# An expert kernel whose first stage gathers two batches at once from high and low parts of the rows, with two more spare weight slots in the later stages

## What was changed

In the first stage the normed rows are kept as two fp32r tensors, a high part (written by ScalarE) and a low part (the difference, made by VectorE). One pass gathers two batches at once, with 256 columns, from the high and the low part; its second half is placed between the two halves of the up product. In the later stages the gather moves behind the pick. The gated and the hidden rows share one buffer, and the slots' outputs share the place of the memory keys and values, so that this guest slot takes a single load. The later stages get three spare slots instead of one. The load of the final gain waits for the residual instead of the last gather.

```diff
-COLUMNS, SQUARES, KEYS_1, KEYS_2, SPARE = range(RING, RING + 5)
-GUEST_SLOTS = {0: (SPARE, KEYS_2, SQUARES, COLUMNS), 1: (SPARE, KEYS_1, SQUARES, COLUMNS),
-               2: (SPARE, KEYS_1, KEYS_2, SQUARES, COLUMNS)}
-SLOTS = RING + 5
+SPARES = SPARE_1, SPARE_2, SPARE_3 = tuple(range(RING, RING + 3))
+KEYS_1, KEYS_2, SQUARES, COLUMNS = range(RING + 3, RING + 7)
+GUEST_SLOTS = {0: (SPARE_1, KEYS_2, SQUARES, COLUMNS), 1: (*SPARES, KEYS_1, SQUARES, COLUMNS),
+               2: (*SPARES, KEYS_1, KEYS_2, SQUARES, COLUMNS)}
+
+OUT_SLOT = {0: KEYS_2, 1: KEYS_1, 2: KEYS_1}
+SLOTS = RING + 7
...
-            free.append((n, slot))
+            if now is None or slot != OUT_SLOT[now]:
+                free.append((n, slot))
...
-    if slot == COLUMNS or (slot == SPARE and m == 0):
+    if slot in SPARES and m == 0:
+        c.sp.wait_ge(*c.x_added.of("w_out", 0, TT - 1))
+    elif slot == COLUMNS:
         c.sp.wait_ge(*((c.logits, 1) if m == 0 else c.logits2.of(m)))
     elif slot == SQUARES:
         c.sp.wait_ge(*c.mean_sq.of(("ffn", m)))
-    elif slot == SPARE:
+    elif slot in SPARES:
         c.sp.wait_ge(*c.x_added.of("w_o", m, TT - 1))
+        c.sp.wait_ge(*c.valued.of("mem", m, MH - 1))
...
+    scalar_high_rows(c, 0)
+    scalar_high_rows(c, 1)
     c.act.wait_ge(c.logits_in, 1)
     c.act.activation(r.ge[:, :, 0:GROUPS], r.les[:, :, 0:GROUPS], ACT.Exp).then_inc(c.group_exp, 1)
-    scalar_keep_rows(c, 0, 0)
     c.act.wait_ge(c.expert_shift, 1)
     c.act.activation(r.ex[:, :, :], r.ex[:, :, :], ACT.Exp).then_inc(c.expert_exp, 1)
-    scalar_keep_rows(c, 0, 1).then_inc(*c.rows_kept.next(0))
+
+
+def scalar_high_rows(c, t):
+
+    c.act.wait_ge(*c.rstd.of(("ffn", 0)))
+    c.act.activation(c.rows_high[:, t], scaled_source(c.x, t), ACT.Copy,
+                     scale=c.stats[:, 2, t:t + 1]).then_inc(*c.rows_high_in.next(t))
+
+
+def low_rows(c, eng, t):
+
+    eng.wait_ge(*c.rows_high_in.of(t))
+    return eng.scalar_tensor_tensor(out=c.rows_low[:, t], in0=scaled_source(c.x, t), scalar=c.stats[:, 2, t:t + 1],
+                                    in1=c.rows_high[:, t].bitcast(F32), op0=ALU.mult, op1=ALU.subtract)
...
+    low_rows(c, vec, 0)
+    low_rows(c, vec, 1).then_inc(*c.rows_kept.next(0))
...
+    s.wide = m == 0
+    if s.wide:
+
+        s.pick = sb(f"{tag}_pick", [P, 2, TT, 2 * P], stack, F32R)
+        s.slots = sb(f"{tag}_slots", [P, KD, 2 * P], stack)
+        flat = c.xr[:, :, :, :].rearrange("p t k n -> p (t k n)")
+        s.gated = s.hidden = flat[:, 0:FF]
+        s.hiddenT = flat[:, FF:2 * FF].rearrange("p (f n) -> p f n", f=KF)
+
+        s.places = [s.slots[:, :, 0:P], s.slots[:, :, P:2 * P], flat[:, 2 * FF:].rearrange("p (k n) -> p k n", k=KD)]
+    else:
+        s.pick = sb(f"{tag}_pick", [P, 2, TT, P], stack)
+        s.slots = sb(f"{tag}_slots", [P, KD, P], stack)
+        s.gated = s.hidden = sb(f"{tag}_gated", [P, FF], stack)
+        s.hiddenT = sb(f"{tag}_hiddenT", [P, KF, P], stack)
     s.pickT = sb(f"{tag}_pickT", [P, 2, T], stack, F32R)
     s.slot_w = sb(f"{tag}_slot_weight", [P, 2, 1], stack)
...
-    s.y_high = sb(f"{tag}_out_high", [P, D], stack, F32R)
-    s.y_low = sb(f"{tag}_out_low", [P, D], stack, F32R)
-    c.guest[SPARE] = sb(f"{tag}_spare_slot", [P, SLOT], stack)[:, :]
+    s.y_high, s.y_low = c.slots_out[OUT_SLOT[m] - KEYS_1]
+    s.y_load = next(n for n in range(c.weights.first("gate", m, 0, 0), len(c.weights.loads))
+                    if c.weights.slot[n] == OUT_SLOT[m])
+    for slot in SPARES[0:sum(g in SPARES for g in GUEST_SLOTS[m])]:
+        c.guest[slot] = sb(f"{tag}_spare_slot_{slot}", [P, SLOT], stack)[:, :]
...
+def tensor_gather_two(c, s, b, half):
+
+    c.pe.wait_ge(*c.built.of(s.m, 2 * b + 1))
+    for j in (2 * half, 2 * half + 1):
+        if half == 1:
+            c.pe.wait_ge(*c.slots_in.of(s.m, b, j - 2))
+        for k in (2 * j, 2 * j + 1):
+            o = c.psum[:, GATHERED[j % 2], k % 2 * 2 * P:(k % 2 + 1) * 2 * P]
+            for t in range(TT):
+                pick = s.pick[:, b % 2, t, :]
+                mm(c, o, c.rows_high[:, t, k, :], pick, t == 0, False)
+                last = mm(c, o, c.rows_low[:, t, k, :], pick, False, t == TT - 1)
+        last.then_inc(*c.gathered.next(s.m, b, j))
...
     gathered = 0
     for q in range(n + 2):
         if q < n:
-            pe.wait_ge(*c.slots_in.of(m, q, 1))
+            pe.wait_ge(*slots_ready(c, s, q))
             if q >= 1:
                 pe.wait_ge(*c.pick_kept.of(m, q - 1))
-            tensor_halves(c, s, "gate", q, tensor_wide(c, s, GATE, q))
+            for half in range(2):
+                tensor_half(c, s, "gate", q, half, tensor_wide(c, s, GATE, q))
         if q >= 2:
             tensor_scatter(c, s, q - 2)
-        if q + 1 < n:
-            tensor_gather(c, s, q + 1)
+        two = s.wide and q % 2 and q + 1 < n
+        if two:
+            tensor_gather_two(c, s, q // 2 + 1, 0)
             gathered = q + 1
         if 1 <= q <= n:
             pe.wait_ge(*c.hidden_kept.of(m, q - 1))
         if q < n:
-            tensor_halves(c, s, "up", q, tensor_wide(c, s, UP, q))
+            tensor_half(c, s, "up", q, 0, tensor_wide(c, s, UP, q))
+            if two:
+                tensor_gather_two(c, s, q // 2 + 1, 1)
+            tensor_half(c, s, "up", q, 1, tensor_wide(c, s, UP, q))
             pe.wait_ge(*c.silu.of(m, q))
             tensor_pick(c, s, q)
+        if not s.wide and q + 1 < n:
+            tensor_gather(c, s, q + 1)
+            gathered = q + 1
         if 1 <= q <= n:
-            pe.wait_ge(*c.slots_in.of(m, gathered, 1))
+            pe.wait_ge(*slots_ready(c, s, gathered))
             tensor_down(c, s, q - 1)
...
+def vector_gain_two(c, s, b):
+    for j in range(4):
+        c.vec.wait_ge(*c.gathered.of(s.m, b, j))
+        for i in range(2):
+            last = c.vec.tensor_tensor(s.places[(2 * b + i) % 3][:, 2 * j:2 * j + 2, :],
+                                       c.psum[:, GATHERED[j % 2], :].rearrange("p (k i s) -> p k i s", k=2, i=2)[:, :, i, :],
+                                       c.gains[:, s.gain, 2 * j:2 * j + 2].unsqueeze(2).to_broadcast([P, 2, P]), ALU.mult)
+        last.then_inc(*c.slots_in.next(s.m, b, j))
...
+        vector_build_pick(c, s, 1)
+        vector_gain_two(c, s, 0)
+        vector_build_pick(c, s, 2)
+    else:
+        vector_gain(c, s, 0)
+        vector_build_pick(c, s, 1)
+    ahead = 3 if s.wide else 2
...
+        if s.wide and q % 2 and q + 1 < n:
+            vector_gain_two(c, s, q // 2 + 1)
...
+            else:
+                act.wait_ge(c.used, c.weights.used_after[s.y_load])
...
-def last_gather_of(c, m):
-    return c.gathered.of(m, (E1 * C1 if m == 0 else E2 * C2) // P - 1, 1)
-
-
 def scalar_final_rows(c, name):
-    scalar_final_gain(c, name, last_gather_of(c, 0 if name[1] == 0 else L2))
+
+    last = E2 * C2 // P - 1
+    scalar_final_gain(c, name, c.gathered.of(L2, last, 1) if name[1] else c.x_added.of("moe", 0, TT - 1))
```

More of the change, by code:

```diff
@@ L335, in program @@
     c.gain_of = gain_of
-    kv = [sb(f"memory_keys_values_{l}", [P, MH * T + TT * MH * MD]) for l in range(L2)]
+    kv, c.slots_out = [], []
+    for l in range(L2):
+        with ExitStack() as same_place:
+            c.slots_out.append([sb(f"slots_{n}_{l}", [P, D], same_place, F32R) for n in ("out_high", "out_low")])
+        kv.append(sb(f"memory_keys_values_{l}", [P, MH * T + TT * MH * MD]))
     c.kT = [x[:, 0:MH * T].rearrange("p (h n) -> p h n", h=MH) for x in kv]
@@ L349, in program @@
         route_one_memory(c, s1)
+        c.rows_high, c.rows_low = (sb(f"normed_rows_{n}", [P, TT, KD, P], s1, F32R) for n in ("high", "low"))
         tensor_turn_raw(c, ("ffn", 0), (0, 1, 2, 3))
@@ L457, in signals @@
     halves = [(m, q, h) for m, q in each for h in range(2)]
-    c.built, c.gathered, c.slots_in = sig("pick_built", each), sig("slots_gathered", halves), sig("slots_gained", halves)
+    gathers = [(0, b, j) for b in range(E1 * C1 // P // 2) for j in range(4)] + [h for h in halves if h[0]]
+    c.built, c.gathered, c.slots_in = sig("pick_built", each), sig("slots_gathered", gathers), sig("slots_gained", gathers)
+    c.rows_high_in = sig("normed_rows_high", [(t,) for t in range(TT)])
     c.silu, c.hidden_in, c.hidden_turned = sig("gate_silu", each), sig("hidden_made", each), sig("hidden_turned", each)
@@ L1112, in route_one_memory, with place @@
     c.r1 = r
-    r.lg = sb("route_logits", [P, TT, GROUPS + E1], stack)
+    flat, at = c.xr[:, :, :, :].rearrange("p t k n -> p (t k n)"), 0
+    def place(*shape):
+        nonlocal at
+        n = TT * int(np.prod(shape))
+        view = flat[:, at:at + n]
+        at += n
+        if len(shape) == 1:
+            return view.rearrange("p (t a) -> p t a", t=TT)
+        return view.rearrange("p (t a b) -> p t a b", t=TT, a=shape[0])
+    r.lg, r.ge, r.gsel, r.les = (place(n) for n in (GROUPS + E1, 8, 8, 8))
+    r.top, r.idxf, r.one_hot, r.c8 = (place(2, 8) for _ in range(4))
```

(94 more changed lines are left out.)

6 lines of the change are left out of this document (1 added, 5 removed).

## The computation

```python
for e in range(N_EXPERTS):                      # first block, 32 experts
    act = jax.nn.silu(t @ w1[e]) * (t @ w3[e])  # 1024 x 512 each
    out = out + combine[:, e:e + 1] * (act @ w2[e])
...
gate, idx = lax.top_k(jnp.swapaxes(affinity, 1, 2), cap)   # second block, 16 experts, cap = 32
x_in = jax.vmap(lambda hb, ib: hb[ib])(h, idx)
a = jnp.einsum('becd,edf->becf', x_in, w_gate)
u = jnp.einsum('becd,edf->becf', x_in, w_up)
y = jnp.einsum('becf,efd->becd', jax.nn.silu(a) * u, w_down)
```

## The kernel as it stood

| | before |
|---|---|
| median of 3 runs | 1439.41 us (1436.11 to 1440.61) |
| the profiled execution | 1435.44 us, its span 1434.1 us |
| PE busy | 1250.7 us (87%) |
| DVE busy | 388.5 us (27%) |
| ACT busy | 215.2 us (15%) |
| read from HBM | 460.49 MB, 322 GB/s over the span |
| chain of waits | PE 37%, issue 33%, DMA 20%, DVE 4% |

### One profiled run, no edit

One profiled execution on the slowest core, in us unless ns is written; L12 is line 12 of the kernel. 1 busy time (PEld: TensorE's weight loads), 2 busy tenths in 40 slices (PEclk: granted clock), 3 DMA queues, 4 the chain that ended last, 5 costly groups with the idle time before them and its releaser, 6 DMA issues.

```text
span 1434.1 us, 16002 instructions
## 1 busy us (share of the span) xinstructions
PE 1250.7 (87%) x6660; PEld 671.2 (47%) x6660; DVE 388.5 (27%) x979; ACT 215.2 (15%) x467; POOL 66.0 (5%) x119
## 2 busy tenths in 40 slices
PE   6999999999999999989999886756699999956755
PEld 5886644454445445355666552311246566412111
DVE  1792412111211211122652431000046333210002
ACT  3022200100100010022340210000015222000001
POOL 0000000000000000000320100000013210000000
PEclk9999999999999999999999998777799999987687
DMA  8954589999999999998404279999994135899995
GB/s 271 392 202 144 205 335 422 420 422 420 421 421 421 421 421 421 421 388 328 161 12 136 92 302 421 422 420 422 414 397 183 59 117 197 329 422 421 421 421 237
DMA packets 89350, 462.63 MB, mean 323 GB/s; under 512 B 13578, under 2 KB 15804, under 8 KB 39612
## 3 DMA queue, kind: packets, MB, share of 16 engines
q1 hardware_dynamic: 88988, 460.52, 80.3%
q10 hardware_dynamic: 288, 1.05, 0.2%
HBM read 460.49 MB, written 1.05 MB: 322 GB/s over the span
## 4 chain that ended last, share of the span: by engine, by line
PE 37%; issue 33%; DMA 20%; DVE 4%; ACT 2%; SPq 2%; POOL 1%; ACTq 0%; POOLq 0%; DVEq 0%
PE psum L614 35%; DMA weight_ring<-w_gate 6%; DMA weight_ring<-w_up 5%; DMA moe_spare_slot<-w_down 4%; DMA weight_ring<-w_down 4%; DMA moe_spare_slot<-w_up 2%; SPq L550 2%; PE psum L1776 1%; ACT columns L744 1%; PE psum L694 1%; POOL l_head_stats L2320 1%; ACT normed_rows L2244 0%; ACTq L1637 0%; PE psum L724 0%; DVE r_affinityT L2612 0%
## 5 line engine op out<-in xcount | busy, mean ns | idle before, releaser
L614 PE MATMUL psum<-weight_ring,moe_slots 128*32 128x512 f32 (+1 forms) x1728 | 312.7, 652 | 52.0 <-DMA weight_ring<-w_gate 25.8
L614 PE MATMUL psum<-weight_ring,moe_hiddenT 128*64 128x512 f32 (+1 forms) x768 | 163.5, 706 | 49.6 <-DMA weight_ring<-w_down 41.9
L614 PEld LDWEIGHTS psum<-weight_ring,moe_slots 128*32 128x32 f32 (+1 forms) x1728 | 91.6, 131 | 238.0 <-issue 232.9
L614 PE MATMUL psum<-weight_ring,columns 128*128 128x512 f32 (+2 forms) x416 | 149.3, 516 | 0.7 <-ACT columns L744 0.7
L614 PE MATMUL psum<-columns,weight_ring 128*128 128x256 f32 x576 | 127.2, 382 | 3.8 <-ACT columns L744 3.8
L614 PEld LDWEIGHTS psum<-columns,weight_ring 128*128 128x128 f32 x576 | 110.0, 192 | 19.5 <-issue 2.5
L1480 ACT ACTIVATE moe_out_high<-psum,moe_slot_weight 128x512 fp32r<-128x512 f32 x48 | 33.0, 687 | 547.0 <-PE psum L614 547.0
L614 PEld LDWEIGHTS psum<-weight_ring,moe_hiddenT 128*64 128x64 f32 (+1 forms) x768 | 46.8, 141 | 145.0 <-issue 144.8
L614 PEld LDWEIGHTS psum<-weight_ring,columns 128*128 128x128 f32 x416 | 75.0, 190 | 69.6 <-issue 68.0
L1418 DVE TENSOR_TENSOR moe_slots<-psum,width_gains 128x512 f32<-128x512 f32 x48 | 33.2, 692 | 259.1 <-PE psum L614 259.1
L1434 DVE SCALAR_TENSOR_TENSOR moe_out_low<-psum,moe_slot_weight,moe_out_high 128x512 fp32r<-128x512 f32 x48 | 36.0, 751 | 237.3 <-ACT moe_out_high L1480 237.3
(11 more groups left out here) (274 smaller groups left out, 1281.7 us busy)
## 6 DMA issues: line engine op xcount, KB each, us to landing
weight_ring<-w SPq DMA_DIRECT2D x156, 1024.0 KB, 20.0
weight_ring<-w_up SPq DMA_DIRECT2D x59, 1024.0 KB, 19.4
weight_ring<-w_gate SPq DMA_DIRECT2D x53, 1024.0 KB, 26.0
weight_ring<-w_down SPq DMA_DIRECT2D x44, 1024.0 KB, 26.6
weight_ring<-w_in SPq DMA_DIRECT2D x18, 1024.0 KB, 14.1
columns<-w SPq DMA_DIRECT2D x9, 1024.0 KB, 18.1
squares<-w SPq DMA_DIRECT2D x9, 1024.0 KB, 20.2
memory_keys_values<-w SPq DMA_DIRECT2D x9, 1024.0 KB, 19.6
```

The lines of the kernel that those rows point to most:

```text
L614: return c.pe.matmul(o, lhsT, rhs, start=start, stop=stop)
```

## Forecast, written ahead of the run

PE and transfers were both taken as near their limits in the first expert stage, transfers as holding stages two and three nearly throughout. 1439.4 + 1.5 + 2.5 - 10 = 1433.4, say 1434 us; range 1427 to 1441 us.

## On the chip

The kernel needs nearly the same time, 0.39% less.

| | before | after |
|---|---|---|
| median of 5 runs | 1440.07 us (1436.11 to 1440.77) | 1434.31 us (1432.19 to 1435.15) |
| the profiled execution, its span | 1435.44 us, 1434.1 us | 1432.44 us, 1431.1 us |
| PE busy | 1250.7 us | 1224.0 us |
| DVE busy | 388.5 us | 396.3 us |

The ratio is 0.9961 with a 95% interval of 0.9944 to 0.9977: 5.8 us faster. The two traced executions lie only 3.0 us apart, since the one of before was faster than all five timed runs. The forecast was 1434 us.

The account below looks back on a forecast made before the run.

Parts of the forecast that it names:

- two more 1 MB slots filled: Second and third expert stages: two more slots each filled in idle time before the queue restarts, 5 us each, 10 us won.
- The gather's saved PE time: First expert stage: 32 records per two batches instead of 64 save 30 us of PE work; almost none reaches the end.
- The delay of the first stage's start: Before the first stage: high and low rows cost about 3.7 us, second pick and bank handover 1.3 us; 5 us later.
- How much of the delay is handed on: First stage's end: queue and last load come 5 us later, about 3.5 us of it slack, so 1.5 us is lost.
- The load of the final gain: After the first stage: its 4.95 us issue on ACT's queue waits for the residual, can push memory columns back 2.5 us.

## Looking back

### Why the time came out as forecast, and which terms did not

**The main cause.** The kernel became 5.8 us faster (0.9961, 0.9944 to 0.9977) because the second and third expert stages start with two more 1 MB slots filled and are held by their transfers: PE waits 60.0 us for weights in the second one even now. The two spare slots are filled while the queue of transfers would stand idle, before these stages begin. The stages, each from its first gate product to its first addition to the residual, are 4.21 and 5.34 us shorter, 9.55 us in all. With one spare slot instead of three they are 5.45 and 5.62 us longer again and the kernel takes 1444.45 us, 0.52% more than before the change (0.34 to 0.70%). The rest of the change in these stages gains nothing: with one spare slot both are longer than before the change, by 1.24 and 0.28 us. The forecast gave the two stages 2 x 2.49 us each, 10 us: right in mechanism and in size.

**The gather's saved PE time reaches the end only in small part: right.** It was forecast that about 30 us of PE work would go and nearly nothing of it be felt, as transfers run at 421 GB/s all through the first stage. The stage became 2.87 us shorter, 445.02 instead of 447.89 us, and PE waits 18.3 us for weights where it waited for none. At first it is faster, 26.5 us per batch instead of 28.0, but when the lead in filled slots is used up, at about 450 us, it falls to the 29.9 us that twelve loads take. With the low part also left out of all but the first gather, PE's waits rose to 29.7 us and the stage ended where it had (632.95 us). The two limits lie close together, and the old stage lay at the PE one: when its gather was moved behind the pick, with a single buffer, a batch took 0.9 us longer (28.9 us) and the stage 460.3 us. On the rate, the Trainium skill, "HBM Reference", Specifications (TRN2), says that a core streaming alone measures about 425 GB/s; the slices here, at 420 to 422, agree.

**The delay of the first stage's start: right in kind, too small.** Forecast were 5 us; it was 6.95. It divides up on the timeline. The high and low rows were to hold the routing chain on VectorE back by 3.7 us; it goes on at 168.78 instead of 164.49 us (4.29 later). The low rows take 2.07 us each and end at 168.87 us. Close behind them lies a cost that the forecast did not name: ScalarE's load of its exponential table, 1.28 us, was made in idle time before and now stands behind the high rows, so that the group exponential ends at 168.28 us. Faster low rows alone would have won some 0.5 us, an estimate from these two ends. The position products, from which each token's slot comes, take 2.34 instead of 1.30 us: PE had stood idle for 5.81 us instead of 1.51, and its granted clock was 0.53 from 175 to 180 us (near the lower level of 1.2 GHz), against 1.00 at these products before. With that the first pick starts another 1.02 us later. The second pick adds 0.65 us, and the gather with its handovers 0.99 us (7.21 against 6.22 us to the first gate product).

**How much of the delay is handed on: mis-sized.** The forecast had the stage end 1.5 us later, with 3.5 us absorbed by slack. It ended 4.08 us later; 2.87 us were absorbed, the distance between the old limit, PE, and the new one, the transfers. That a delay of the start passes straight through once transfers are the limit was shown on one chip by two kernels that both leave the low part out of the later gathers. One of them makes no low rows at all and puts the exponentials ahead of the high rows: it starts 8.3 us earlier, its first stage ended 8.5 us earlier, and it took 1426.45 against 1432.48 us.

**The load of the final gain: this step failed.** The forecast charged 2.5 us, because the issue of that load holds ScalarE's queue for 4.95 us and would now begin later, ahead of the memory columns. It does begin later, but it got shorter, 2.41 us. Before the change the queue was free 4.84 us after the residual addition had begun; with the old first stage and the later issue it was free 4.91 us after. The memory product started 5.95 us after the residual addition, against 5.87 us before: moving the load costs nothing. Why the issue is shorter is open. In the changed kernel that distance is 7.15 us, 1.3 us more. It goes with an idle time of 5.84 us on PE before its next transposes, which the trace puts down to issue, where it was 3.19 us and ended with ScalarE's scaled rows. This idle time is 5.7 to 5.8 us in all five traces with the gather of two batches and 3.2 us in all three with the old one, so it belongs to the first stage's part of the change. Why PE goes on so late there, behind the branch around the code for overfull experts, is open.

**A term that was missing.** Between the first stage's end and the second stage's first gate product another 1.6 us were lost. In the traced execution most of it lay in the router's products and in the products that only keep PE busy beside them: their granted clock was 0.72 and 0.60 from 825 to 835 us, against 0.87 and 0.79 for the same products before, from 820 to 830 us. But in another traced execution of the changed kernel the same part took 22.86 us instead of 24.13 (22.46 before), and the stretch was still 213.67 us. So the clock there is not shown to be the cause, and the cause is open. With the old first stage the whole stretch was 211.98 us, 1.0 us over before, and with the new one 213.84.

**The sum.** Forecast: +1.5, +2.5, -10. Traced: +4.08, +2.88, -9.55, and -0.4 in layer 2's mixer, -3.0 in all. The medians differ by 5.8 us, because the traced execution of before was 4.6 us under its median and the one of after 1.9 us. In which stretch the slower executions of the kernel before lose their time is not known. So the hit of 1434 against 1434.31 us is in part luck: the gain was well sized, the loss was put 3 us too low, and what made up for it is a difference between medians and traces that no step of the forecast had in it. With the old first stage put back and the later stages' slots kept, the kernel took 1428.13 us beside 1432.20 us for the whole change and 1438.46 us for the kernel before, on one chip. The first stage's part of this change costs about 4 us.

### What to carry to other kernels

Where a stage is held by transfers from its first product on, a buffer that can be filled in the idle time before it is worth its bytes over the rate. Here that was 2.5 us per MB by the forecast and 2.7 to 2.8 us per MB measured, and it can be forecast from one line of slices. Faster compute in a stage whose transfers are already at full rate is worth only the distance between the two limits (2.9 us here out of some 27), but a delay of the first freed slot is paid in full once the transfers are the limit (8.5 us at the end for 8.3 us at the start). So when work is moved ahead of such a stage to save work inside it, price the delay first.

### What the runs showed of the hardware

- Reading in steps of 32 bytes did not cost every pass alike, for 128x1024 float32 elements. ScalarE's scaled copy took 2.14 us in such steps and its squares in sequence 1.07 us. VectorE's pass that combines two tensors took 2.07 us with one of them read in such steps (the low rows) and 1.24 us with both in sequence (the final rows). But VectorE's scaling of one tensor took 1.14 us in such steps. The Trainium skill, "SBUF — State Buffer", Door 1: The DMA port swizzle, says that accesses which cross to a new 16-byte line each time pay a penalty; the first two pairs agree, the last pass, quicker than VectorE's pass in sequence, gives no sign of one, and no run changed the stride alone.
- A gather record of 256 fp32r columns starts 0.12 us after the one before it at a granted clock of 1.00, and one of 128 float32 columns, of which a product needs two, takes the same 0.117 us. So fp32r in a high and a low part covers twice the columns with the same number of records. At a granted clock of 0.50 (180 to 185 us) the starts lie 0.213 us apart.
